# The recurrence's values: a centring matrix product replaced by a plain transpose and a VectorE centring

### What does this kernel compute?

```python
def step(S, inp):                    # one token of the scan
    r_t, w_t, k_t, v_t, kk_t, kka_t = inp
    sa = jnp.einsum('bhvk,bhk->bhv', S, kk_t)
    S = (S * w_t[:, :, None, :]
         - sa[..., None] * kka_t[:, :, None, :]
         + v_t[..., None] * k_t[:, :, None, :])
    y_t = jnp.einsum('bhvk,bhk->bhv', S, r_t)
    return S, y_t
...
def head_group_norm(y, w, b):
    mu = jnp.mean(y, axis=-1, keepdims=True)
    var = jnp.mean(jnp.square(y - mu), axis=-1, keepdims=True)
    yn = (y - mu) * lax.rsqrt(var + GN_EPS)
    ...
```

### Which lines change?

`turn(c, 1)` transposes the values as they are, against the identity. The eviction by ScalarE goes. VectorE does it instead, in `centred(c)`: a sum over the 64 channels of each head, from PSUM, and one operation that adds -1/64 of it to the values in PSUM and writes `tok["v"]`. It stands in VectorE's order after `states(5)` and ahead of `masked_low(2)`. The semaphore `turned` now counts three turns of a step, and those that waited for the values' eviction wait for `centred`.

```diff
             def turned(c, k):
...
                 else:
-                    act.activation(tok[("v", "be", "kd")[k - 1]][:, :, :],
+                    act.activation(tok[("be", "kd")[k - 2]][:, :, :],
                                    ROT[k % 2][:, :].rearrange("p (b t) -> p b t", t=P), ACT.Copy)\
                         .then_inc(S("turned"), 1)
...
                 swapped(c, 2)
-                turned(c, 1)
                 if not last:
                     keys(c + 1, 1 - q)
...
                 if k < 2:
                     pe.wait_ge(S("mk"), 2 * c + k + 1)
                 else:
-                    pe.wait_ge(S("turned"), 4 * c + k - 1)
+                    pe.wait_ge(*((S("turned"), 3 * c + 1) if k == 2 else (S("centred"), c + 1)))
                 src = (kap, vT, bet, kd)[k]
                 for b in range(TB):
                     tk = slice(b * P, (b + 1) * P)
-                    if k == 1:
-                        m = pe.matmul(ROT[k % 2][:, tk], src[:, tk], C["center"], start=True, stop=True)
-                    else:
-                        m = pe.transpose(ROT[k % 2][:, tk], src[:, tk], C["ident"])
+                    m = pe.transpose(ROT[k % 2][:, tk], src[:, tk], C["ident"])
                 m.then_inc(S("turn_mm"), 1)
...
-                pe.wait_ge(S("turned"), 4 * c + 4)
+                pe.wait_ge(S("turned"), 3 * c + 3)
+                pe.wait_ge(S("centred"), c + 1)
...
+            def centred(c):
+
+                byhead = lambda ap: ap.rearrange("p (n k) -> p n k", k=HD)
+                dve.wait_ge(S("turn_mm"), 4 * c + 2)
+                dve.tensor_reduce(vsum[:, :], byhead(ROT[1][:, :]), AX_X, ALU.add).then_inc(S("vsum"), 1)
+                dve.wait_ge(S("vsum"), c + 1)
+                dve.scalar_tensor_tensor(out=byhead(tok["v"].rearrange("p b t -> p (b t)")),
+                                         in0=vsum.rearrange("p (n o) -> p n o", o=1).broadcast_to([P, 2 * TB, HD]),
+                                         scalar=-1.0 / HD, in1=byhead(ROT[1][:, :]), op0=ALU.mult, op1=ALU.add)\
+                    .then_inc(S("centred"), 1)
...
                 added(1)
                 states(5)
+                centred(c)
                 masked_low(2)
                 states(6)
```

More of the change, by code:

```diff
@@ L518, in rwkv_phase @@
         chan = sbt(ctx, "chan", [P, 2, 6])
+        vsum = sbt(ctx, "vsum", [P, 2 * TB])
         affine = sbt(ctx, "affine", [P, 2])
```

### What did one profiled run look like?

One profiled execution on the slowest core, in us unless ns is written; L12 is line 12 of the kernel. 1 busy time (PEld: TensorE's weight loads), 2 busy tenths in 40 slices (PEclk: granted clock), 3 DMA queues, 4 the chain that ended last, 5 costly groups with the idle time before them and its releaser, 6 DMA issues.

```text
span 2099.1 us, 43637 instructions
## 1 busy us (share of the span) xinstructions
PE 1920.3 (91%) x18926; PEld 1481.0 (71%) x18926; DVE 1256.7 (60%) x1856; ACT 902.3 (43%) x1377; POOL 90.6 (4%) x117
## 2 busy tenths in 40 slices
PE   4999789999999999899999999999888599999997
PEld 2677666666666666678888888887655378888885
DVE  5572167777777777644555455446557668777532
ACT  3242255646556556533222222335345554444321
POOL 2000000000000000400000000000010000000000
PEclk8999999999999999999999999999998799999998
DMA  3224311111011111133222322322110032323331
GB/s 111 75 90 136 101 45 39 41 44 41 29 44 41 44 31 38 43 131 102 100 96 96 101 93 98 98 93 71 51 41 21 10 106 95 100 92 101 93 91 68
DMA packets 50876, 154.13 MB, mean 73 GB/s; under 512 B 8448, under 2 KB 10752, under 8 KB 50304
## 3 DMA queue, kind: packets, MB, share of 16 engines
q1 hardware_dynamic: 50688, 151.35, 22.2%
HBM read 145.04 MB, written 6.29 MB: 72 GB/s over the span
## 4 chain that ended last, share of the span: by engine, by line
PE 50%; DVE 3%; ACT 2%; issue 1%; POOL 0%; POOLq 0%; ACTq 0%; DVEq 0%
PE bank L1537 14%; PE bank L1536 14%; PE bank L1538 14%; PE bank L1624 1%; PE bank L1625 1%; PE bank L1626 1%; PE bank L1661 0%; DVE room L2246 0%; DVE room L2213 0%; PE bank L1644 0%; PE bank L1705 0%; PE bank L1696 0%; PE bank L1607 0%; PE bank L1672 0%; PE bank L1669 0%
## 5 line engine op out<-in xcount | busy, mean ns | idle before, releaser
L1743 ACT ACTIVATE w_hi<-raw 128x1024 fp32r<-128x1024 f32 (+2 forms) x194 | 196.5, 1014 | 491.1 <-PE bank L1538 453.3
L1536 PE MATMUL bank<-h_hi,w_hi 128*128 128x512 f32 x896 | 349.8, 390 | 0.0
L1538 PE MATMUL bank<-h_hi,w_lo 128*128 128x512 f32 x896 | 348.6, 389 | 0.0
L1537 PE MATMUL bank<-h_lo,w_hi 128*128 128x512 f32 x896 | 348.6, 389 | 0.0
L151 DVE TENSOR_TENSOR w_lo<-raw,w_hi 128x1024 fp32r<-128x1024 f32 (+2 forms) x200 | 235.3, 1177 | 152.7 <-ACT w_hi L1743 151.9
L1536 PEld LDWEIGHTS bank<-h_hi,w_hi 128*128 128x128 f32 x896 | 168.2, 188 | 35.7 <-issue 0.7
L1537 PEld LDWEIGHTS bank<-h_lo,w_hi 128*128 128x128 f32 x896 | 168.2, 188 | 35.5 <-issue 0.7
L1538 PEld LDWEIGHTS bank<-h_hi,w_lo 128*128 128x128 f32 x896 | 168.2, 188 | 34.9
L144 PE MATMUL bank<-xg_hi,g_hi 128*128 128x512 f32 x256 | 103.3, 403 | 26.4 <-DVE xg_lo L151 18.3
L700 ACT ACTIVATE swapT<-invT 64x256 f32<-64x256 f32 x192 | 79.7, 415 | 106.8 <-DVE invT L1252 56.3
L145 PE MATMUL bank<-xg_lo,g_hi 128*128 128x512 f32 x256 | 101.4, 396 | 0.0
(11 more groups left out here) (371 smaller groups left out, 4142.8 us busy)
## 6 DMA issues: line engine op xcount, KB each, us to landing
raw<-in_w_conv SPq DMA_DIRECT2D x64, 512.0 KB, 3.2
raw<-in_w_up SPq DMA_DIRECT2D x44, 512.0 KB, 3.2
raw<-in_w_out SPq DMA_DIRECT2D x32, 512.0 KB, 3.8
raw<-in_w_in SPq DMA_DIRECT2D x20, 512.0 KB, 3.3
g_raw<-in_w_g SPq DMA_DIRECT2D x16, 512.0 KB, 3.3
g_raw<-in_w_r SPq DMA_DIRECT2D x16, 512.0 KB, 3.8
w_k<-in_w_k SPq DMA_DIRECT2D x16, 512.0 KB, 3.3
w_v<-in_w_v SPq DMA_DIRECT2D x16, 512.0 KB, 3.7
```

Of the source, the lines that this page charges most:

```text
L1536: pe.matmul(to, whi, hi, start=begin, stop=False)
L1537: pe.matmul(to, whi, lo, start=False, stop=False)
L1538: last = pe.matmul(to, wlo, hi, start=False, stop=end)
L1743: act.activation(w_hi[:, g % RING, 0:width], raw[:, g % RAW, 0:width], ACT.Copy).then_inc(S("whi"), 1)
```

### How fast was the old version?

| | |
|---|---|
| time, median of 3 runs | 2104.53 us (2099.44 to 2105.26) |
| the profiled execution: its time, its span | 2100.87 us, 2099.1 us |
| busy: TensorE / VectorE / ScalarE, share of the span | 91% / 60% / 43% |
| the 16 evictions of the values: the first and the last begin at | 290.5 us, 863.6 us |
| one step (their distance / 15) | 38.2 us |
| busy in one step (480.8 to 519.0 us): TensorE / VectorE / ScalarE | 35.26 / 29.13 / 22.30 us |
| granted TensorE clock in that step | 1.00 |

### What was expected?

A ping-pong between VectorE and TensorE was taken to hold the step; about 0.5 us more a step gives 8 us over 16 steps, or 10 if nothing comes back; 2104.5 + 8.5 gives 2113 us, range 2106 to 2120.

### Did it help?

The edit hardly moved the run time (+0.49%).

The changed kernel takes 2111.86 us, the median of 9 runs (2106.51 to 2117.68), against 2102.17 us (2099.44 to 2107.31, 9 runs) before: a ratio of 1.0049, 95% interval 1.0035 to 1.0064. It is 9.7 us slower. The profiled execution was one of the longest: 2117.59 us, with a span of 2115.8 us, 16.7 us above the profiled execution of before.

What follows compares the result with a forecast made beforehand.

Steps and rivals of the forecast that it cites:

- the mechanism of the sum: At the level-2 masking: VectorE's added 1.45 us, less idle time, overlap and give-back, leaves about 0.5 us a step.
- ping-pong with TensorE: Around the change: VectorE's transpose of the inverse, TensorE's low products 0.12 us later, VectorE's masking after 0.73 us idle.
- The faster turn on TensorE: Turning the values: 0.66 us as a transpose, 1.16 as a product; the 0.5 us gained only lengthens TensorE's wait.
- The size of the delay: At the level-2 masking: 1.45 us of VectorE work, less 0.73 idle and some 0.07 overlap, starts it 0.65 us later.
- The overlap with the neighbours: Around VectorE's two added operations: overlapping neighbouring instructions takes in some 0.07 us of their time.
- The place of the give-back: Ahead of the low-rank products: TensorE's 0.17 us wait for ScalarE's keys, which aren't delayed, gives a little back.
- The reduction's price: VectorE's reduction of 512 elements from PSUM: 0.65 us, by a masking operation's 0.69 us.
- The way to no loss: Later in the step: VectorE's waits for ScalarE's roots and the state's products swallow the delay; about 2102 us.

### Why was the prediction right?

The forecast was 2113 us (2106 to 2120), slower; 2111.9 us was measured, 0.49% above the kernel before (0.35% to 0.64%). As a rise, 8.5 us was forecast from 2104.5, and 9.7 measured from 2102.2. The direction and the cause came as forecast, and the mechanism of the sum makes some 5.6 of the 9.7 us; the rest was not in it.

**The main cause is the place of VectorE's two centring operations in the order of its work.** They stand between two halves of a ping-pong with TensorE, where VectorE used to idle for 0.73 us, and take 1.37 us (0.68 and 0.69). The masking of level 2 therefore comes 4.59 us behind that of level 1, not 4.08, and nothing later in the step makes up for it. With the second operation moved into the next idle gap, and everything else as in the changed kernel, the kernel took 2104.4 us where the changed one takes 2111.9 and the kernel before 2101.8: 7 of the 9.7 us. The sharpest pair had seven idle waits a step added on TensorE: with both operations in the one gap it took 2113.4 us, 11.7 above the kernel before on its chip, and with them in two gaps 2099.3, 0.4 below it. With the old product on TensorE but VectorE's operations in the changed kernel's place it took 2113.3 us, all of the loss.

**The faster turn on TensorE is worth nothing: right.** It was said to lengthen only TensorE's wait for the same inverse. The changed kernel's TensorE waits 0.61 us for it, and the low products of level 2 still begin 0.15 us after the inverse is there. With the transpose alone, the masking of level 2 came 4.08 us behind that of level 1, as before.

**The size of the delay: the mechanism right, the sum a little too large.** The reduction, put at 0.65 us, took 0.68; the scaled addition, put at 0.76 us after an operation of the same kind on SBUF, took 0.69. The overlap with the neighbours was put at 0.07 us for both together; VectorE's operations overlap by 0.08 us on either side (the reduction begins at 480.39, the state before it ends at 480.47; the masking begins at 481.71, the addition ends at 481.79). So the masking was 0.50 us late, not 0.65. Net: 0.35 us a step where about 0.5 was forecast, 5.6 us over 16 steps where 8 was forecast.

**The place of the give-back: wrong, its size right by luck.** The prediction took 0.17 us off, because TensorE waited that long for ScalarE's keys ahead of the low-rank products. The row gives no such wait (its idle time ends by "issue"), and the changed kernel has the same 0.17 us there, 0.49 us after ScalarE's last operation on the keys. What came back, 0.16 us, came back one group of products earlier: the level's second products had begun 0.98 us after the masking, held up by a dense product of TensorE itself, and now begin 0.83 us after it.

**The reduction's price.** It was put at 0.65 us, close to a masking operation's 0.69, and took 0.68. The page "VectorE: DVE Perf Modes" of the Trainium skill, in "Rules for kernel authors", calls the reduction the slowest of VectorE's operations; here, over 512 fp32 elements from PSUM, it was no slower (0.68 us) than the addition (0.69 us).

**What the sum left out: TensorE's stops in single steps.** That the total came within 1.2 us is partly luck. In single steps TensorE stops for 0.9 to 2.5 us where it waits for nothing that the profile shows; each of the 38 such stops in the traces ends 1.2 to 1.6 us after a transfer of instructions has ended, so I take them for waits for code. Behind some of them its clock goes from 2.4 to 1.2 GHz (granted 0.50) for some 3 us. The prediction put all this at nothing. In the profiled executions the recurrence was 11.0 us longer in the changed kernel, of which the late level's 0.35 us a step makes 5.3. The three kernels with the late level (the changed one, the one with the old product put back, and the one with seven idle waits a step) have 579.4 to 580.7 us from the first step's scores to the last one's; the five without it have 566.3 to 572.8. So the late level goes along with about as much time again, lost in disturbed steps, in one trace of each kernel. Why is open.

That the places of the stops move with the length of TensorE's program is shown: with the seven idle waits, which restore the old length, the long stops among the scores returned to the three steps in which the kernel before has them. But that kernel had two other stops besides, and took 2113.4 us, no less than the changed one.

**The way to no loss, that later waits swallow the delay, did not happen.** VectorE's wait for ScalarE's roots is 1.69 us in both kernels, its wait for the state's products 1.1 us, and from a step's last masking to the next step's scores it is 16.75 us in both: each engine's next wait hangs on the delayed level, as was argued.

**Still open** is also why the transpose alone, with the old eviction and no centring, was slower (ratio 1.0029, 1.0011 to 1.0046) without a late level. Its undisturbed steps are as long as before, and its trace has eight of the stops where that of the kernel before has three, so what its recurrence lost, 3.7 us, lies in disturbed steps; what brings the stops on isn't shown. That transposes in the product's place bring down TensorE's clock isn't borne out: in all eight traces, from the first step's scores to the last one's, the clock falls 13 times, each time within 2 us behind the end of a stop, and the changed kernel's undisturbed step has a granted clock of 1.00. And with the transposes kept, the two operations in two gaps and the seven waits, the kernel was as fast as before (0.9997, 0.9982 to 1.0012).

### What carries over to other kernels?

An operation is not priced by an engine's busy share (VectorE is busy for 60% of the span here) but by the idle gap in which it stands: what exceeds the gap goes onto the chain, once a step. Before moving work to an idle engine, list its gaps along the chain and give each gap one operation that fits: the same two operations cost 7 us less when they stood in two gaps than in one (some 12 us less where TensorE had the seven idle waits). And an engine that gains time ahead of a wait gains nothing.

### What did the runs show of the hardware?

In these traces TensorE stops for 0.9 to 2.5 us where it waits for no semaphore that the profile shows. All 38 such stops in the recurrence, in one trace of each of the eight kernels, ended 1.2 to 1.6 us after a 16.4 KB transfer of instructions had ended, which came every 6 us or so; so I take them for waits for code. The long ones among the scores moved when TensorE's program got 7 instructions a step shorter, and moved back when seven idle waits were added; but two kernels with the same program on TensorE didn't have all their stops in common, so the length says where a stop can come, not whether it does. Of the 12 stops of 1.88 us or longer, ten were followed by some 3 us at half the clock (granted 0.50), and two, of 2.27 and 2.42 us, were not; three of the shorter ones were, of 1.13 to 1.28 us.

The runs of one such kernel can scatter widely: with the two gaps it ranged from 2095.25 to 2115.62 us over 12 runs, while the kernel before stayed between 2095.78 and 2106.31 in 23. That the stops make this scatter isn't shown. A difference of half a per cent between such kernels needs many runs, and its cause is better read from undisturbed steps than from the totals.

A plain fp32 transpose of a 128x512 operand took 0.66 us where a product with a 128x128 matrix took 1.16 us, with 4 matmul instructions in the profile and not 8.
